# Attention's queries and keys with activations stationary, turned in 32x32 blocks and moved by DMA

## What was changed

Queries and keys (chunks 16 to 31) go by `by_rows`. For each of their four groups ScalarE copies the rows out of PSUM with the tokens' norm, VectorE turns 32x32 blocks, one DMA stores the turned blocks to HBM and four DMAs fetch them back with the blocks in place. The two groups of queries are then put in order by GpSimd; the keys are read by the score products in runs of 32 tokens. The evacuation of these four groups by VectorE is gone. The four stores and the loads stand in the queue of the weight loads. All later counts of the semaphores used shift.

```diff
-IN1_ROWS = 4
+IN1_ROWS = 2
+IN1_TURNS = 4
...
+        query_rows, query_turned = ffw(2048, 1024).rearrange("p (a c) -> p a c", a=2), ffw(3072, 1024)
+        query_blocks = [gw(10240 + 1024 * (n % 2), 1024) for n in range(4)]
...
+            def put_queries(n):
+                def put(i):
+                    if i == 3 + n // 2:
+                        sp.wait_ge(sem("blocks_turned"), n + 1)
+                        if n:
+                            sp.wait_ge(sem("blocks_loaded"), 64 * n)
+                        sp.dma_start(up_turned_dram, query_turned).then_inc(sem("blocks_stored"), 16)
+                return put
+            def take_queries(n):
+                def take(i):
+                    if i == 3 + n // 2:
+                        sp.wait_ge(sem("blocks_stored"), 16 * (n + 1))
+                        if n >= 2:
+                            sp.wait_ge(sem("queries_ordered"), n - 1)
+                        for j in range(4):
+                            sp.dma_start(block_rows(query_blocks[n], j), block_column(up_turned_dram, j)).then_inc(sem("blocks_loaded"), 16)
+                return take
...
+                    at={1: both(put_queries(0), put_queries(2)), 2: both(take_queries(0), take_queries(2)),
+                        5: both(put_queries(1), put_queries(3)), 6: both(take_queries(1), take_queries(3))},
...
+            for n in range(2):                                        # GpSimd
+                pool.wait_ge(sem("blocks_loaded"), 64 * (n + 1))
+                for a in range(2):
+                    last = pool.tensor_copy(in_blocks(tiles(gw(8192 + 1024 * n, 1024))[:, :, a * P:(a + 1) * P]), staged_half(query_blocks[n], a))
+                last.then_inc(sem("queries_ordered"), 1)
...
+            def query_evacuation(no):                                 # ScalarE
+                act.wait_ge(sem("chunks_multiplied"), 8 * IN1_ROWS + 4 * no + 4)
+                if no:
+                    act.wait_ge(sem("blocks_turned"), no)
+                for a in range(2):
+                    last = A(query_rows[:, a, :], bank(2 * (no % 2) + a), ACT.Copy, scale=tok[:, 4 + a:5 + a])
+                last.then_inc(sem("rows_read"), 1)
...
-                slot(1) + 1: lambda: decay(1),
+                slot(1) + 1: lambda: (decay(1), query_evacuation(0)),
+                23: lambda: query_evacuation(1),
+                27: lambda: query_evacuation(2),
...
-                slot(5) + 1: lambda: decay(5),
+                slot(5) + 1: lambda: (decay(5), query_evacuation(3)),
...
+            def in_order(z, hd, a):
+                return gw(z + hd * S + a * P, P) if a < 2 else gw(z + hd * S, S)
+            def in_runs(z, hd, a):
+                blocks = gw(z + 1024 * (hd // 4), 1024).rearrange("p (i a k r) -> p k a i r", i=4, a=2, r=32)[:, hd % 4]
+                return blocks[:, a] if a < 2 else blocks
-            def last_queries(zq, zk, b, n0, done):
+            def last_queries(keys, zq, zk, b, n0, done):
...
-                    at = (n0 + n) * S
-                    last = mm(bank(b, 2)[:, n * S:(n + 1) * S], gw(zq + at + P, P), gw(zk + at, S), start=True, stop=True)
+                    last = mm(bank(b, 2)[:, n * S:(n + 1) * S], in_order(zq, n0 + n, 1), keys(zk, n0 + n, 2), start=True, stop=True)
...
             def attention_scores(n):
+                if n < 2:
+                    pe.wait_ge(sem("blocks_loaded"), 64 * (3 + n))
                 if n == 0:
-                    pe.wait_ge(sem("banks_read"), 8)
+                    pe.wait_ge(sem("queries_ordered"), 2)
...
+            def turn_queries(no):                                     # VectorE
+                dve.wait_ge(sem("rows_read"), no + 1)
+                if no:
+                    dve.wait_ge(sem("blocks_stored"), 16 * no)
+                for a in range(2):
+                    last = V.transpose(block_columns(query_turned, a), query_rows[:, a, :].rearrange("p (k j c) -> p k j c", k=4, c=32))
+                last.then_inc(sem("blocks_turned"), 1)
...
             def evac_first(i, gr, late=False):
+                if i in (2, 3):
+                    turn_queries(2 * i + gr - 4)
```

## The computation

```python
u = rms_norm(h, ln_mix_pre[l])
hq, hf, hi, hg, aq, ak, av = jnp.split(u @ w_in[l], split_at, axis=-1)
o_rec = hgrn2_mixer(hq, hf, hi, hg, lb_all[l], hgrn_norm[l])
o_att = dilated_attention_mixer(aq, ak, av)     # 8 heads of 128
...
s = jnp.einsum('brhnqe,brhnke->brhnqk', qb, kw) * (E ** -0.5)
```

## Baseline

| what | value |
|---|---|
| time, median of 3 runs (lowest to highest) | 2448.49 us (2448.19 to 2449.17) |
| the profiled execution's own time; its span | 2449.34 us; 2447.6 us |
| TensorE (PE) busy | 2430.4 us, 99% |
| VectorE (DVE), ScalarE (ACT), GpSimd (POOL) busy | 1376.4, 1156.9, 124.0 us |
| share of PE in the chain of waits | 98% |
| granted TensorE clock | 0.999 |
| store of up_turned_rows, 512 KB, issue to landing (median of 22) | 3.0 us |

### One profiled run, no edit

One profiled execution on the slowest core, in us unless ns is written; L12 is line 12 of the kernel. 1 busy time (PEld: TensorE's weight loads), 2 busy tenths in 40 slices (PEclk: granted clock), 3 DMA queues, 4 the chain that ended last, 5 costly groups with the idle time before them and its releaser, 6 DMA issues.

```text
span 2447.6 us, 29160 instructions
## 1 busy us (share of the span) xinstructions
PE 2430.4 (99%) x11800; PEld 2050.7 (84%) x11800; DVE 1376.4 (56%) x1109; ACT 1156.9 (47%) x1073; POOL 124.0 (5%) x140
## 2 busy tenths in 40 slices
PE   8999999999999999999999999999999999999998
PEld 7999888888888888888888889888888888888886
DVE  6877645656666666444555574554545444444445
ACT  5534554655656565333554364444343433433344
POOL 4000000001111010000000000000010100000000
PEclk9999999999999999999999999999999999999999
DMA  7545545587777777755665554556666767665553
GB/s 250 188 156 171 169 168 185 195 288 238 235 244 249 240 237 258 257 189 190 222 231 173 189 172 155 189 181 214 221 209 214 229 206 224 226 214 193 190 206 121
DMA packets 256579, 507.20 MB, mean 207 GB/s; under 512 B 10422, under 2 KB 30828, under 8 KB 255596
## 3 DMA queue, kind: packets, MB, share of 16 engines
q1 hardware_dynamic: 256056, 505.64, 62.5%
q10 hardware_dynamic: 436, 0.30, 0.0%
HBM read 480.73 MB, written 25.17 MB: 207 GB/s over the span
## 4 chain that ended last, share of the span: by engine, by line
PE 98%; ACT 1%; DVE 0%; DMA 0%; issue 0%; SPq 0%; DVEq 0%; ACTq 0%
PE ps L1209 27%; PE ps L1211 27%; PE ps L1210 27%; PE ps L1194 4%; PE ps L1195 2%; PE ps L1202 2%; PE ps L1203 2%; PE ps L1201 2%; PE ps L1167 1%; PE ps L1454 1%; ACT w_hi L647 0%; DMA raw<-in_w_in_dram 0%; DVE w_lo L1663 0%; PE ps L1461 0%; PE ps L1602 0%
## 5 line engine op out<-in xcount | busy, mean ns | idle before, releaser
L1663 DVE TENSOR_TENSOR w_lo<-raw,w_hi 128x2048 fp32r<-128x2048 f32 x427 | 987.9, 2314 | 1025.7 <-ACT w_hi L647 1025.2
L647 ACT ACTIVATE w_hi<-raw 128x2048 fp32r<-128x2048 f32 x427 | 818.5, 1917 | 1244.4 <-PE ps L1211 1059.0
L1209 PE MATMUL ps<-w_hi,xa 128*128 128x512 f32 x1728 | 673.7, 390 | 0.8 <-DVE w_lo L1663 0.8
L1211 PE MATMUL ps<-w_hi,xa 128*128 128x512 f32 x1728 | 672.4, 389 | 0.0
L1210 PE MATMUL ps<-w_lo,xa 128*128 128x512 f32 x1728 | 672.3, 389 | 0.0
L1209 PE MATMUL ps<-w_hi,g 128*128 128x512 f32 x1216 | 475.2, 391 | 0.0
L1211 PE MATMUL ps<-w_hi,g 128*128 128x512 f32 x1216 | 473.3, 389 | 0.0
L1210 PE MATMUL ps<-w_lo,g 128*128 128x512 f32 x1216 | 473.1, 389 | 0.0
L1209 PEld LDWEIGHTS ps<-w_hi,xa 128*128 128x128 f32 x1728 | 324.3, 188 | 69.0 <-DVE w_lo L1663 0.9
L1211 PEld LDWEIGHTS ps<-w_hi,xa 128*128 128x128 f32 x1728 | 324.3, 188 | 67.7
L1210 PEld LDWEIGHTS ps<-w_lo,xa 128*128 128x128 f32 x1728 | 324.4, 188 | 66.7
(11 more groups left out here) (320 smaller groups left out, 1648.1 us busy)
## 6 DMA issues: line engine op xcount, KB each, us to landing
raw<-in_ffn_w_dram SPq DMA_DIRECT2D x132, 1024.0 KB, 5.2
raw<-in_w_in_dram SPq DMA_DIRECT2D x95, 1024.0 KB, 5.1
raw<-in_w_up_dram SPq DMA_DIRECT2D x88, 1024.0 KB, 5.8
raw<-in_w_down_dram SPq DMA_DIRECT2D x44, 1024.0 KB, 5.2
raw<-in_w_out_dram SPq DMA_DIRECT2D x32, 1024.0 KB, 5.0
raw<-in_w_pg_dram SPq DMA_DIRECT2D x16, 1024.0 KB, 5.1
raw<-in_pl_w_gate_dram SPq DMA_DIRECT2D x16, 1024.0 KB, 5.1
up_turned_rows<-h SPq DMA_DIRECT2D x22, 512.0 KB, 3.0
```

What stands on the lines that cost most here:

```text
L647: A(w_hi[j % SPLIT][:, :], raw[s][:, :], ACT.Copy).then_inc(sem("w_hi_ready"), 1)
L1209: mm(o, high, hi, start=begin, stop=False)
L1211: return mm(o, low, hi, start=False, stop=end)
L1663: V.tensor_tensor(w_lo[j % SPLIT][:, :], raw[j % RAW][:, :], w_hi[j % SPLIT][:, :].bitcast(F32), ALU.subtract).then_inc(sem("w_lo_ready"), 1)
```

## On the chip

The kernel needs nearly the same time, 0.15% less.

The kernel with the change takes 2445.28 us (median of 20 runs, 2444.38 to 2445.89), the kernel before 2448.94 us (20 runs, 2448.19 to 2449.90). The ratio is 0.9985 with a 95% interval of 0.9979 to 0.9991: 3.66 us or 0.15% faster.

What follows compares the result with a forecast made beforehand. The prediction took TensorE to bound the kernel, busy for 2430 of 2448 us. From 2448.5 us it subtracted 5.0 us for sixteen faster chunks, counting added work as hidden or free: 2443.5 us, range 2442.0 to 2446.2.

Steps and rivals of the forecast that it cites:

- even chances on either side of 0.2%: Whole kernel: chance 0.50 of faster by over 0.2%, 0.44 of within 0.2%, 0.06 of slower by over 0.2%.
- the narrow form pays 0.31 us a chunk: Query and key chunks: weights stationary, 256 tokens moving takes 5.75 us; activations stationary, 512 columns moving takes 5.44.
- the added work costs nothing by itself: Per group, ScalarE's copies (1.25 us) and VectorE's transposes (1.38, replacing a 1.22 evacuation) were to fit beside TensorE.
- Keys read in runs of 32: Attention's score products: the only work added to TensorE, counted as free.
- The forecast's rival, weight loads late behind the stores (12 us): Weight queue: loads behind four group stores make TensorE wait 3 us each, about 2455.5 us; slower by over 0.2% got 0.06.
- 16 x 0.315 = 5.0 us from the critical path: Sixteen query and key chunks on TensorE: each saves 0.315 us, together 5.0 us off the critical path.
- looked for waits only at the four new groups: Last group, looked at closest: ScalarE's copies end about 215.8, VectorE comes at 217.42, so it need not wait.
- the base: Time of the kernel before, from which the forecast subtracted its saving: 2448.5 us.

## Looking back

### Why the prediction was right on the cause and missed two waits

The measured time, 2445.28 us, lies in the forecast range of 2442.0 to 2446.2, 1.78 us above its sum of 2443.5. The range was wide enough to take in the two waits told below, but no term of the forecast stood for them: that part is luck. The forecast put even chances on either side of 0.2%; the kernel got 0.15% faster, and the interval of 0.09% to 0.21% does not settle the side.

**The saving comes from TensorE's products, as forecast.** The main cause of the 3.66 us is that a chunk of attention's queries and keys takes 24 products of 512 columns in 5.44 us, where it took 48 of 256 in 5.76. With the old products put back and all else of the change kept, the kernel took 2449.12 us against 2449.08 for the kernel before, and the sixteen chunks 105.08 us against 105.12. With the new form but each product cut into two of 256 columns, it took 2448.76 us, and the sixteen chunks 105.09. So the whole gain goes with the number of products; the forecast had said only that the narrow form pays 0.31 us a chunk, and left open why.

**That the added work costs nothing by itself held.** ScalarE's copies (1.25 us a group), VectorE's turnings (1.30), the stores and loads and GpSimd's copies stand beside TensorE; with the old products and all of this work the sixteen chunks took as long as in the kernel before. Keys read in runs of 32, which the forecast counted as free without a row for it, were free: the three chunks with the scores took 8.97, 9.03 and 9.08 us before and after. The forecast's rival, weight loads late behind the stores (12 us), did not come: TensorE's only listed waits in this part are for VectorE, 0.9 us in all, and none is for a weight.

**The step that failed is "16 x 0.315 = 5.0 us from the critical path".** It took the gain of every chunk as given, looked for waits only at the four new groups, and overlooked the recurrent mixer, whose levels VectorE merges between the chunks. Levels 2 and 3 are multiplied at the start of chunks 25 and 28, after VectorE has merged the level before. For level 3 the chain from a chunk's end is ScalarE's high part (1.92 us), VectorE's low part (2.29) and the merge (1.33). TensorE began that level 183.92 - 178.27 = 5.65 us after the end of chunk 26 in the kernel before, and 180.98 - 175.34 = 5.64 after the change, though the chunk between had shrunk from 5.76 us to 5.44. For level 2 VectorE needs 164.49 - 153.20 = 11.29 us from the end of chunk 22 to the end of the merge (11.25 after), while two chunks went from 11.51 to 10.88. So these chains set when the two levels start, and shorter products only made TensorE wait longer: the profile lists 0.61 us before level 2 and 0.30 before level 3. Counted by the chunks, 8.09 - (7.80 - 0.32) = 0.61 and 7.80 - (7.77 - 0.32) = 0.35 us were lost: 0.96 of the 5.0. The sixteen chunks fell by 4.04 us, from 105.12 to 101.08.

The trace before had the sign of it. It lists no wait there, but the two levels started 0.29 and 0.27 us after the product ahead of them, where products followed each other in 0.12: the chains already ended last, by about 0.17 and 0.15 us, and left no room for a shorter chunk. With the two levels moved to the middle of their chunks the waits were gone, the sixteen chunks took 99.71 us and the kernel 2444.26 us. That is 1.37 us less in the sixteen chunks than after the change: the 0.96 that it had lost, and about 0.4 that the kernel before paid too.

**The rest of the distance.** Of the 1.78 us between 2443.5 and 2445.28, 0.96 are these waits. Another 0.45 is the base: the three runs before the forecast had a median of 2448.49 us, twenty have 2448.94. What is left, 0.4 us, is not pinned down: from the end of chunk 31 to the last chunk's high part it took 2215.24 us in the trace before and 2215.47 after, but 2215.23 to 2215.47 over the traces of all six kernels, which do nearly the same work there.

### What to carry to other kernels

When TensorE is full, the same arithmetic in half as many products of twice the columns saved a fixed time per product, here 13 ns, and the change of layout that this needed was free, as other engines had room. Before booking such a gain for every chunk, look for chains on the other engines that restart with each chunk and have no room left: a chain of 5.65 us hardly showed beside a chunk of 5.76 and cost 0.3 us beside one of 5.44. A list of waits can miss such a chain; the starts of what TensorE does next show it. Work that TensorE has to wait for at a chunk's start may be free in the middle of it.

### What the runs showed of the hardware

**A fixed time per product.** At a granted clock of 0.999 of full speed (2.4 GHz) a product of 512 columns takes 5.44/24 = 226.7 ns and one of 256 takes 5.755/48 = 119.9 ns. The 256 columns between them take 226.7 - 119.9 = 106.8 ns, which is one column a cycle at 2.4 GHz (106.7 ns). By that, columns are 213.3 and 106.7 ns, so 13.4 and 13.2 ns remain, at both sizes, whichever operand stands still, and also where each stationary operand is loaded twice in a row for two products of 256. Each product has a weight load of its own (11416 of either after the change), and no run parts the product's share of the 13 ns from the load's. The first chunks of the phase, 16 products of 512 and 16 of 256, bear it out: 16 x 226.7 + 16 x 119.9 = 5.55 us, and in the trace before two such chunks end 66.30 - 60.75 = 5.55 us apart. The Trainium skill, page "TensorE: Matmul & The Clock Gate", section "Back-to-back issue gap", gives N/2.4 + 2.5 ns for an isolated product and says that in a stream of weight loads and products both set the spacing. An estimate by the 2.5 ns would be 24 x 2.5 ns = 0.06 us saved a chunk; the trace shows 0.31 for these products, each with its own weight load, and the measurement decides.

**GpSimd's copy slows VectorE's operations beside it.** While GpSimd copied from 173.19 to about 175.6 us, two of VectorE's products of 128x512 took 1.10 and 1.09 us; with the copy moved behind the merge they took 0.68 and 0.69. There the copy (181.20 to about 182.5) stood beside an operation on one tensor and a constant, TENSOR_SCALAR of 128x384, which took 0.68 us where it takes 0.36 after the change, so an operation with one tensor input was slower beside it too. The Trainium skill, page "GPSIMD Engine Reference", section "1. Specifications", says that the two engines share SBUF interfaces and contend when a VectorE instruction has two SBUF inputs; the trace agrees for the products. Here it cost no time, because VectorE, when it was not slowed, waited 0.74 us for ScalarE instead.
